# A gMLP, attention and ConvFFN layer on eight cores: Pool makes most of the gate products, and five value rows take split weights

**Profiler page.** How to read it: one execution, slowest core, us unless ns; L and a number is a source line. 1 busy time by engine, 2 the same in 40 slices (tenths; PEclk the granted TensorE clock), 3 DMA queues, 4 the chain that set the end, 5 groups by cost and what they waited for, 6 DMA issues and landing times.

```text
span 292.6 us, 6623 instructions; the slowest of 8 cores (291.5 to 292.6 us)
## 1 busy us (share of the span) xinstructions
PE 282.5 (97%) x2441; PEld 258.3 (88%) x2441; DVE 238.8 (82%) x533; ACT 194.7 (67%) x367; POOL 49.2 (17%) x76
## 2 busy tenths in 40 slices
PE   8899999999999999999999989999999999999991
PEld 3599888999989888888999979999999999999990
DVE  3477567699899879885698984989999998999963
ACT  3587145478458888775949321998988869696800
POOL 0000250001366322000300001100000000115430
PEclk9999999999999999999999999999999999999998
DMA  6999999999999889549699897999999999999202
GB/s 182 293 329 334 239 320 314 293 321 329 353 295 313 224 227 314 176 133 257 197 266 292 265 310 199 239 299 303 325 316 310 333 302 303 276 313 317 79 0 78
DMA packets 22831, 77.29 MB, mean 264 GB/s; under 512 B 3536, under 2 KB 3952, under 8 KB 22672
## 3 DMA queue, kind: packets, MB, share of 16 engines
q1 hardware_dynamic: 22368, 75.89, 84.5%
q0 software_dynamic: 288, 0.70, 0.6%
q10 hardware_dynamic: 144, 0.29, 0.3%
HBM read 75.59 MB, written 1.27 MB: 263 GB/s over the span
## 4 chain that ended last, share of the span: by engine, by line
PE 79%; DVE 8%; ACT 4%; DMA 4%; issue 3%; SPq 1%; DVEq 0%; ACTq 0%
PE ps L1198 21%; PE ps L1219 16%; PE ps L1182 10%; PE ps L1204 10%; PE ps L1248 8%; PE ps L1251 4%; DMA x<-xt 4%; DVE w_lo L791 4%; PE ps L1306 2%; PE ps L1145 2%; PE ps L1347 2%; PE ps L1329 1%; PE ps L1289 1%; PE ps L1232 1%; ACT w_hi L565 1%
## 5 line engine op out<-in xcount | busy, mean ns | idle before, releaser
L565 ACT ACTIVATE w_hi<-w 128x1024 fp32r<-128x1024 f32 (+1 forms) x106 | 108.7, 1034 | 25.6 <-DMA w<-wall 23.2
L791 DVE TENSOR_TENSOR w_lo<-w,w_hi 128x1024 bf16<-128x1024 f32 (+1 forms) x94 | 111.9, 1207 | 3.6 <-ACT w_hi L565 2.4
L1198 PE MATMUL ps<-hl,w_hi 128*128 128x284 f32 x560 | 90.6, 304 | 0.5 <-DVEq L824 0.5
L1198 PEld LDWEIGHTS ps<-hl,w_hi 128*128 128x128 f32 x560 | 76.1, 189 | 3.9 <-issue 3.7
L1204 PE MATMUL ps<-b,w_lo 128*128 128x142 bf16 x560 | 47.7, 226 | 0.0
L1204 PEld LDWEIGHTS ps<-b,w_lo 128*128 128x128 bf16 x560 | 34.7, 98 | 4.6
L1248 PE MATMUL ps<-ghl,w_hi 128*128 128x280 f32 x176 | 28.5, 303 | 0.0
L574 ACT ACTIVATE tmp<-ps 128x142 f32<-128x142 f32 x64 | 17.9, 280 | 15.8 <-PE ps L1204 15.5
L1219 PE MATMUL ps<-a_op,w 128*128 128x142 f32 x192 | 24.8, 286 | 0.1
L1219 PEld LDWEIGHTS ps<-a_op,w 128*128 128x128 f32 x192 | 23.7, 189 | 0.4 <-issue 0.4
L1248 PEld LDWEIGHTS ps<-ghl,w_hi 128*128 128x128 f32 x176 | 23.7, 189 | 0.0
(11 more groups left out here) (158 smaller groups left out, 392.7 us busy)
## 6 DMA issues: line engine op xcount, KB each, us to landing
w<-wall SPq DMA_DIRECT2D x128, 512.0 KB, 9.4
w<-wall SPq DMA_DIRECT2D x8, 384.0 KB, 9.3
row<-rows SPq DMA_DIRECT2D x1, 1600.0 KB, 23.8
x<-xt SPq DMA_DIRECT2D x4, 384.0 KB, 9.7
xa<-xa SPq DMA_DIRECT2D x1, 568.0 KB, 14.5
w<-ws SPq DMA_DIRECT2D x1, 512.0 KB, 22.4
tab<-tabs SPq DMA_DIRECT2D x1, 384.0 KB, 12.3
y<-s_pa SPq DMA_DIRECT2D x1, 280.0 KB, 2.4
```

Source lines behind the costliest of these rows:

```text
L565: act.activation(high_part(n), raw(n), ACT.Copy).then_inc(w_hi_done, 1)
L791: dve.tensor_tensor(low_part(n), raw(n), high_part(n).bitcast(F32), ALU.subtract).then_inc(w_lo_done, 1)
L1198: pe.matmul(bank(n)[:, 0:2 * NA], high_part(slot)[:, P * k:P * k + P], hl[:, k].rearrange("p h t -> p (h t)"), start=k == 0, stop=k == KT ...
```

**Old kernel.**

- time, median of 3 runs: 295.22 us (294.72 to 295.23)
- span of the profiled execution, slowest core: 292.6 us (cores 291.5 to 292.6)
- PE busy: 282.5 us (97%)
- DVE busy: 238.8 us (82%)
- ACT busy: 194.7 us (67%)
- POOL busy: 49.2 us (17%)
- granted TensorE clock, mean: 0.995
- HBM read: 75.59 MB, 263 GB/s over the span

**Reference program.**

```python
def conv_ffn(h, w_up, w_conv, b_conv, w_down, conv_state):
    up = h @ w_up
    a, val = jnp.split(up, 2, axis=-1)
    a_ext = jnp.concatenate([hist, a], axis=1)
    c = b_conv + sum(w_conv[i] * a_ext[:, i:i + S] for i in range(CONV_W))
    out = (jax.nn.gelu(c) * val) @ w_down
    return out, a_ext[:, -(CONV_W - 1):]
...
x = x + conv_ffn(rms_norm(x, ln_ffn_g), ...)
y = rms_norm(x, ln_final_g)
```

**Patch.** Of the 22 gate and value rows, the first 18 get their product from Pool, and the low half of the first 16 is made there too. The last two pairs' products and the last three pairs' low halves stay on VectorE, which now waits for Pool's earlier ones. Value rows 4, 8, 12, 16 and 20 turn from whole to split.

```diff
-            "a": m < 4 or m > 20, "val": m % 4 == 0 or m < 4 or m > 20}.get(kind, False)
+            "a": m < 4 or m > 20, "val": m < 4 or m > 20}.get(kind, False)
...
+            def gated_pair(f):
+                pair = slice(f % ROWS_DEEP, f % ROWS_DEEP + 2)
+                pool.wait_ge(conv_gelu, f + 2)
+                pool.wait_ge(*out_of(UNIT["val", f]))
+                pool.wait_ge(*out_of(UNIT["val", f + 1]))
+                if f >= ROWS_DEEP:
+
+                    pool.wait_ge(g_lo, f - ROWS_DEEP + 2)
+                    pool.wait_ge(g_b, f - ROWS_DEEP + 2)
+                pool.tensor_tensor(gsrc[:, pair, :], vv[:, pair, :], cv[:, pair, :], ALU.mult).then_inc(g_ready, 2)
+
+            def gated_lows(f):
+                pool.wait_ge(g_hi, f + 2)
+                pool.tensor_tensor(ghl[:, f:f + 2, 1, :], gsrc[:, f % ROWS_DEEP:f % ROWS_DEEP + 2, :], ghl[:, f:f + 2, 0, :].bitcast(F32), ALU.subtract)\
+                    .then_inc(g_lo, 2)
...
                 if kind == "a":
                     keep_tail(m)
+                    if m >= 4 and m % 2 == 0:
+                        gated_pair(m - 4)
+                    if m >= 6 and m % 2 == 0:
+                        gated_lows(m - 6)
...
                 if f:
                     convolve(f - 1, 2)
-                if f >= 4 and f % 2 == 0:
-                    gated_pair(f - 4)
-                if f >= 6 and f % 2 == 0:
-                    gated_lows(f - 6)
...
                     weight_low(BEFORE_GATES)
+                    dve.wait_ge(g_ready, FT - 4)
                     gated_pair(FT - 4)
+                    dve.wait_ge(g_lo, FT - 6)
                     gated_lows(FT - 6)
                     gated_pair(FT - 2)
                     gated_lows(FT - 4)
```

**Effect.** The kernel now needs 2.2% more time.

The changed kernel takes 301.71 us (301.16 to 301.76), against 295.23 us (294.72 to 295.37) for the kernel before: a ratio of 1.0219, 95% interval 1.0203 to 1.0236, 6.5 us slower. In experiments 1 to 3 and the first run of 4, TensorE was granted a lower clock on part of the cores in nearly every execution, so they are read by the spans of the cores at full clock (0.99 or more): 291.85 us there for the kernel before, the median of 30 such spans.

A forecast was written before the change was run, and what follows sets the result against it. VectorE, the fullest engine beside TensorE, was taken to bound the kernel: 2 us late plus 5 to 9 us, less 4.8 us forgiven by banks, gives about +2 to +6 us. Predicted 297.0 us, range 293.2 to 301.0.

The forecast's parts named there:

- Its own sum: TensorE's end: 2 us late plus 5 to 9 us on VectorE less 4.8 us, about +2 to +6 us.
- the rival case: Pool's work falls into VectorE's PSUM reads and convolutions, VectorE keeps pace: 293.3 us; chance of faster 0.30.
- What TensorE saves: Five value rows split: products of 1.61 us for 1.99 us on TensorE, 1.9 us given back.
- That VectorE and Pool shut each other out: Gate and value rows: VectorE's work, even on paper, grows because Pool and VectorE get in each other's way.
- The size of a hold-up: Each of Pool's 17 operations holds up the next w_lo by about 0.47 us, 8 us if none hides.
- The total forecast for VectorE: Gate and value rows: VectorE carries 5 to 9 us more.
- That a Pool operation must wait for a PSUM read: Each Pool operation must slip in where VectorE reads PSUM, 0.22 us.
- the 0.69 us forecast: Pool's 128x280 multiply should take about 0.69 us, twice VectorE's time.
- the subtraction: PSUM banks forgive 4.8 us, three products of 1.61 us, of VectorE's added 5 to 9 us and 2 us lateness.
- That w_down has no slack on VectorE: The stage of w_down has nearly no slack on VectorE to win the loss back; no size given.

The follow-up runs named there:

- experiments 1 to 3: Changed kernel with five value rows whole again, 292.95 us; kernel before with only those rows split, 296.8 us; changed kernel with Pool's operations cut to 4 columns, 292.2 us.
- the first run of 4: Kernel before plus 17 Pool multiplies and subtractions of 128x280 that nobody waits for; two cores at full clock took 299.1 and 299.9 us.

**Why the prediction was wrong in size and right in direction.**

The prediction was 297.0 us, 293.2 to 301.0, slower with a chance of 0.60; the kernel takes 301.7 us, 6.5 us slower than before. Its own sum, +2 to +6 us on 295.2 us, gives 297.2 to 301.2: the forecast lay under all of it, and the range ended 0.2 us short of it. The only reason given for going lower is the rival case in which the 1.9 us saved on TensorE come whole. Even the top of the sum is 0.5 us short.

**The main cause.** VectorE was already full in the stage of the gate and value rows (10.00 us of every 10 from 196 to 236 us), and the change gave it about 6.4 us more. The five split rows add 5 x (1.13 + 0.22) = 6.7 us of weight subtractions and sums. The move to Pool was to make room for them and made none: it takes 17 x 0.36 = 6.1 us off VectorE, and Pool's operations hold VectorE's others up by 5.8 us (37 w_lo at 1.295 us for 1.21, 42 convolution steps at 0.406 for 0.354, 20 small steps at 0.238 for 0.215). With the split rows alone, cores at full clock took 296.8 us against 291.85 us for the kernel before, +5.0 us; with the move to Pool alone 292.95 us, +1.1 us; 6.1 of the 6.5 us together. With both, but Pool's operations cut to 4 of 140 columns, cores at full clock took 292.2 us against the changed kernel's 298.6 us.

**What TensorE saves** (1.9 us, five products at 1.61 us for 1.99) was right on paper but is never seen. With Pool's operations cut to 4 columns, and so without the hold-ups, w_down began only 0.84 us sooner than in the kernel before, and TensorE lost 0.93 us again waiting for a w_lo.

**That VectorE and Pool shut each other out** was right. It was read from two w_lo that took 3.19 us for 2.35 beside a Pool multiply. Adding 17 Pool multiplies and subtractions that nobody waits for to the kernel before cost 7.7 us (302.15 against 294.41 us), and 17 fills of about the same duration cost nothing (ratio 0.9985). The Trainium skill, SBUF — State Buffer, section "Who interferes with whom", says that a VectorE instruction with two SBUF inputs contends with a GpSimd instruction that reads SBUF, not with one that only writes it, and that a VectorE instruction with at most one SBUF input doesn't, outside the modes in which it uses both of its ports. The traces agree on all three: w_lo 1.59 us for 1.21 beside a Pool product, 1.19 us beside fills, and the sums of a PSUM bank and one SBUF tile 0.28 to 0.31 us throughout.

**The size of a hold-up** was put at 0.47 us an operation, the time of Pool's 0.69 us beyond a PSUM read of 0.22. Measured are 0.38 us on w_lo and 0.32 us on the convolution step, 0.70 us a pair of rows. The total forecast for VectorE, 5 to 9 us, held the measured 6.4. That a Pool operation must wait for a PSUM read was not so: with the move alone one got in between two w_lo that followed each other directly, and the two took 2.94 us for 2.35. A Pool operation that doesn't have to wait takes 0.79 us with two inputs (in the move alone), not the 0.69 us forecast; VectorE's takes 0.44. The Trainium skill, GPSIMD Engine Reference, section "Elementwise — side-by-side cycle accounting", has a ratio of 1.96 between the two for a `tensor_tensor` of 2048 float32 elements, and here, at 280, it is 1.8.

**The step that failed** is the subtraction: 5 to 9 us of added work, less 2.8 us that the PSUM banks still forgive (three products of 1.61 us, less the 2 us of lateness already there), +2 to +6 us. For the value rows it holds: w_down started 3.75 us later, and 6.4 - 2.8 is 3.6. But the banks only let TensorE run ahead of VectorE; they take nothing off VectorE's own lateness. By the fifth step of w_down TensorE needs VectorE's last gate products and low halves and the w_lo made right after them, and there it was 6.16 us late, the whole 6.4 us but for 0.2. On the way it waited 1.22 us for Pool's last low half (1.76 us long, ended 0.1 us before TensorE went on) and 0.82 us for that w_lo. The first wait adds nothing of its own: in the kernel with 17 Pool operations that nobody waits for it is missing, and the wait at the fifth step is 1.22 us. That w_down has no slack on VectorE was written down, but only as a reason why nothing is won back; that the lateness hidden until then would be called in was left out of the sum. In the other kernels VectorE's added work and TensorE's delay at that step go together too, within 1.4 us: 1.2 and 1.4 us with the move alone, 6.7 and 5.3 with the split rows alone, 0.6 and 0.3 with the small Pool operations, 9.0 and 7.9 with the extra ones. With 2.8 us taken off, the sum falls short of the delay by 2.6 us in the changed kernel and by 1.7 us with the extra operations. With the split rows alone the delay lies midway, 1.4 us from either; why some of the lateness stayed hidden there, no run shows.

**What to carry to other kernels.**

Moving an elementwise operation with SBUF inputs from a full VectorE to Pool frees nothing when VectorE's other work reads two SBUF tiles: here 0.72 us was taken off and 0.70 us came back as longer instructions. Look at the mean time of the instructions that did not change. When an engine is full, count its work over the stage and on to the next place where TensorE needs its last result; buffers put a delay off, they don't take it away. And a product that is shorter on TensorE is worth nothing when its preparation (here 1.35 us of VectorE for 0.38 us of TensorE) lands on the engine that sets the pace.

**What the runs showed of the hardware that was not expected.**

- A Pool multiply issued during a w_lo waits for that w_lo to end, however small it is: a product of 128x8 took 1.16 us in the mean, a low half of the same size, right behind it, 0.20 us, and a product of 128x280 took 1.73 us where 0.79 is enough. It doesn't need a PSUM read to get in. In the kernel with the move alone a product got in between two w_lo that follow each other directly, and the two took 2.94 us for 2.35, 0.59 us more; in the changed kernel, where a PSUM read lies between, it is 0.38 us:

```profile
220.01 2.94 DVE L811 TENSOR_TENSOR w_lo<-w,w_hi 128x1024 bf16<-128x1024 f32 x2
```

```profile
220.14 1.73 POOL L525 TENSOR_TENSOR gsrc<-vv,cv 128x280 f32<-128x280 f32 x1
```

- The convolution step, a scalar_tensor_tensor with two SBUF inputs, is held up like the tensor_tensor: 0.67 us for 0.35. So was the small a_row step of 128x4, 0.75 us for 0.21 once, at 249.16 us of the changed kernel:

```profile
249.16 0.75 DVE L1019 SCALAR_TENSOR_TENSOR a_row<-a_row,col 128x4 f32<-128x4 f32 x1
```

- Which instruction is struck depends on where Pool gets in: w_lo and the convolution step in the changed kernel, w_lo and VectorE's low half in the kernel with extra Pool work.
